# Half-head swaps of the rotary embedding: eight ScalarE copies become eight SBUF to SBUF transfers issued by GpSimd

**Profiler page.** The page is one execution under the profiler, slowest core; times in us unless marked ns, Lnnn a source line. Parts: engine busy times, 40 slices in busy tenths (PEclk is TensorE's granted clock), DMA queues, the critical chain, the costliest instruction groups (busy, mean ns, idle before and its releaser), DMA issues.

```text
span 415.2 us, 7419 instructions; the slowest of 8 cores (410.0 to 415.2 us)
## 1 busy us (share of the span) xinstructions
PE 380.4 (92%) x3055; PEld 371.8 (90%) x3055; DVE 260.1 (63%) x355; ACT 218.1 (53%) x369; POOL 57.4 (14%) x57
## 2 busy tenths in 40 slices
PE   7848970999999999999899999999999999999991
PEld 5848970999998999999899999999999999999991
DVE  3435449677678675589975884366635664376843
ACT  4455991248665655534565653365434643456530
POOL 0000378040010000075321000000000000000330
PEclk9996996799999999999999999999999999999997
DMA  7989621444443544544564566545753567545402
GB/s 192 341 220 336 204 93 51 153 154 152 153 151 103 154 153 152 180 148 159 172 215 145 204 199 215 196 128 179 251 167 141 183 191 234 154 153 161 144 2 101
DMA packets 20193, 70.40 MB, mean 170 GB/s; under 512 B 2240, under 2 KB 2624, under 8 KB 20160
## 3 DMA queue, kind: packets, MB, share of 16 engines
q1 hardware_dynamic: 20160, 69.94, 52.4%
HBM read 68.88 MB, written 1.05 MB: 168 GB/s over the span
## 4 chain that ended last, share of the span: by engine, by line
PE 74%; DVE 4%; POOL 2%; issue 1%; ACT 1%; POOLq 0%; DVEq 0%
PE PS L242 23%; PE PS L244 22%; PE PS L243 22%; DVE M_lo L756 1%; POOL z_raw L1096 1%; PE PS L287 1%; POOL z_raw L1094 1%; DVE M_lo L981 1%; DVE z_raw L975 1%; PE PS L281 1%; PE PS L338 1%; PE PS L283 1%; PE PS L282 1%; PE PS L353 1%; PE PS L390 1%
## 5 line engine op out<-in xcount | busy, mean ns | idle before, releaser
L744 DVE TENSOR_TENSOR W_lo<-RAW,W_hi 128x1024 fp32r<-128x1024 f32 x118 | 148.3, 1259 | 44.7 <-ACT W_hi L516 42.5
L516 ACT ACTIVATE W_hi<-RAW 128x1024 fp32r<-128x1024 f32 x118 | 124.6, 1056 | 95.6 <-PE PS L244 75.6
L242 PE MATMUL PS<-H_hi,W_hi 128*128 128x256 f32 (+1 forms) x528 | 154.6, 293 | 10.4 <-ACT q_raw L543 7.5
L243 PE MATMUL PS<-H_lo,W_hi 128*128 128x256 f32 (+1 forms) x528 | 152.3, 288 | 0.0
L244 PE MATMUL PS<-H_hi,W_lo 128*128 128x256 f32 (+1 forms) x528 | 152.2, 288 | 0.0
L242 PEld LDWEIGHTS PS<-H_hi,W_hi 128*128 128x128 f32 x528 | 103.6, 196 | 15.2 <-ACT q_raw L543 7.9
L243 PEld LDWEIGHTS PS<-H_lo,W_hi 128*128 128x128 f32 x528 | 103.6, 196 | 0.0
L244 PEld LDWEIGHTS PS<-H_hi,W_lo 128*128 128x128 f32 x528 | 103.6, 196 | 0.0
L242 PE MATMUL PS<-M_hi,W_hi 128*128 128x256 f32 x208 | 59.3, 285 | 1.5 <-DVE M_lo L981 1.2
L243 PE MATMUL PS<-M_lo,W_hi 128*128 128x256 f32 x208 | 58.8, 283 | 0.0
L244 PE MATMUL PS<-M_hi,W_lo 128*128 128x256 f32 x208 | 58.8, 283 | 0.0
(11 more groups left out here) (155 smaller groups left out, 358.4 us busy)
## 6 DMA issues: line engine op xcount, KB each, us to landing
RAW<-weights SPq DMA_DIRECT2D x118, 512.0 KB, 3.5
G<-rows SPq DMA_DIRECT2D x5, 512.0 KB, 13.0
RAW<-weights SPq DMA_DIRECT2D x4, 256.0 KB, 8.5
mem_x<-memT SPq DMA_DIRECT2D x2, 512.0 KB, 13.3
yT<-G SPq DMA_DIRECT2D x4, 256.0 KB, 2.6
XC<-xT SPq DMA_DIRECT2D x2, 320.0 KB, 8.8
C<-small SPq DMA_DIRECT2D x1, 640.0 KB, 15.0
XC<-xT SPq DMA_DIRECT2D x1, 480.0 KB, 5.7
```

Source lines behind the costliest of these rows:

```text
L242: pe.matmul(out, wh, hi, start=start, stop=False, skip_group_check=shared)
L243: pe.matmul(out, wh, lo, start=False, stop=False, skip_group_check=shared)
L516: act.activation(W_hi[s % W_SLOTS][:], RAW[s % RAW_SLOTS][:], ACT.Copy).then_inc(sig["w_hi"], 1)
L744: dve.tensor_tensor(W_lo[s % W_SLOTS][:], RAW[s % RAW_SLOTS][:], f32(W_hi[s % W_SLOTS][:]), ALU.subtract)\
```

**Old kernel.**

| what | value |
|---|---|
| median of three runs | 417.46 us |
| profiled execution: time / span of its slowest core (core 1) | 417.04 us / 415.2 us |
| spans of the eight cores | 410.0 to 415.2 us |
| mean granted TensorE clock of core 1 | 0.969 |
| busy: PE / DVE / ACT / POOL | 380.4 / 260.1 / 218.1 / 57.4 us |
| 48 to 60 us: busy ACT / PE / DVE, of 12.0 us | 11.73 / 11.88 / 4.21 us |
| 60 to 73.4 us: busy PE / DVE / POOL, of 13.4 us | 0.03 / 13.40 / 11.43 us |
| L756 `M_lo` (128x256), eight times: shortest / median / longest | 474 / 1997 / 2570 ns |

**Reference program.**

```python
def rope(x, positions):                       # keys: 2 heads, queries: 8 heads
    ...
    x1 = x[..., :half]; x2 = x[..., half:]    # half = 32
    return jnp.concatenate([x1 * cos - x2 * sin, x2 * cos + x1 * sin], axis=-1)

h = rms_norm(x, attn_norm_g[l])
q_a, k_a, v_a, z_b, q_m = jnp.split(h @ w_in[l], IN_SPLITS, axis=-1)
o_a = swa_sink_attention(rope(q_a), rope(k_a), v_a, swa_sinks[l])
o_b = spatial_gating(jax.nn.gelu(z_b), ...)
k_m, v_m = jnp.split(rms_norm(mem, mem_norm_g[l]) @ w_mem_kv[l], 2, axis=-1)
o_m = memory_cross_attention(q_m, k_m, v_m)
gates = jax.nn.sigmoid(h @ w_gate[l] + b_gate[l])
x = x + merged(gates, o_a, o_b, o_m) @ w_out[l]
x = x + jnp.square(relu(rms_norm(x, ffn_norm_g[l]) @ w_ff1[l])) @ w_ff2[l]
return rms_norm(x, final_norm_g)
```

**Modification.** The copies of 32 partitions each on ScalarE are dropped. GpSimd issues a transfer in place of each: four for the keys as soon as they are evicted, ahead of its power for the x rows, and four for the queries (32 partitions x 1024 elements each) after that power. The waits of the rotary products count 16 for each transfer.

```diff
@@ scalar
-            def rotate(dst, src, j, name):
-                o = 32 * (j ^ 1)
-                act.activation(dst[32 * j:32 * j + 32, :], src[o:o + 32, :], ACT.Copy).then_inc(name, 1)
             slot(5)
-            act.wait_ge(sig["act_evicted"], 1)
-            for j in range(4):
-                rotate(k_rot, k_raw, j, sig["k_rotated"])
-            act.wait_ge(sig["act_evicted"], 5)
             slot(6)
-            rotate(q_rot, q_raw, 0, sig["q_rotated"])
-            rotate(q_rot, q_raw, 1, sig["q_rotated"])
             slot(7)
             for j in range(MT):
                 square_rows(3 + j, ST_MEM_MS + j, sig["mem_sum"], j)
             act.wait_ge(sig["mem_sum"], MT)
             mean_square(st[:, ST_MEM_MS:ST_MEM_MS + MT], ST_MEM_MS, MT, sig["mem_ms"])
-            rotate(q_rot, q_raw, 2, sig["q_rotated"])
-            rotate(q_rot, q_raw, 3, sig["q_rotated"])
             slot(8)
@@ gpsimd
             pool.wait_ge(sig["power_set"], 1)
+            def rotate(dst, src, name):
+                for j in range(4):
+                    o = 32 * (j ^ 1)
+                    pool.dma_start(dst[32 * j:32 * j + 32, :], src[o:o + 32, :]).then_inc(name, 16)
+
+            pool.wait_ge(sig["act_evicted"], 1)
+            rotate(k_rot, k_raw, sig["k_rotated"])
             pool.wait_ge(sig["x_ms"], 1)
             power(st[:, ST_RSTD:ST_RSTD + 3], st[:, ST_MS:ST_MS + 3], 3, sig["x_rstd"])
+            pool.wait_ge(sig["act_evicted"], 5)
+            rotate(q_rot, q_raw, sig["q_rotated"])
...
-            pool.wait_ge(sig["k_rotated"], 4)
+            pool.wait_ge(sig["k_rotated"], 4 * 16)
...
-            pool.wait_ge(sig["q_rotated"], 4)
+            pool.wait_ge(sig["q_rotated"], 4 * 16)
```

**Estimate beforehand.** The prediction took TensorE's 13.5 us wait for mem_rows as the bound around the change: 6.5 us gained less 0.8 for transfers, about 5.7, giving 411.8 us, between 409.0 and 415.8.

**After the run.** About level: a run takes 0.46% less time than it did.

The ratio of the time after to the time before is 0.9954, 95% interval 0.9934 to 0.9975: faster by 0.46%, which of 417.7 us is 1.9 us. The executions compared took 415.4 to 416.5 us. The forecast was 411.8 us and a gain of 5.7 us: the direction came out, and a third of the size.

The account below looks back on a forecast made before the run.

Parts of the forecast that it names:

- The forecast's 6.5 us: Gain before the transfers' charge: mem_rows, which TensorE waits for, ends at 66 to 67 us instead of 73.0.
- TensorE stands for `mem_rows`, and what is won there stays: TensorE's longest wait, 13.5 us, is for mem_rows; behind the memory strips its own work bounds it, so the gain stays.
- GpSimd's products start 2.8 us earlier: With 6.25 us of copies off ScalarE, the memory mean square comes near 51.5 us, not 54.3, and GpSimd's rotary products follow.
- The transfers cost 0.5 to 1 us: 0.66 MB among the weight loads, about 2 us of DMA time; the keys' quarter falls on loads TensorE waits for.
- The six `M_lo` subtractions ahead of `mem_rows` slip in behind GpSimd's short key products: VectorE meets three short key products before the long query products; mem_rows comes at 66 to 67 us, 6 to 7 earlier.
- GpSimd's own cost of issuing: GpSimd's time over its eight transfer issues: no charge in the sum, named only as a possible way to a slower end.
- The way to a slower end: Slow issues or queued transfers make rotary products collide with all six subtractions, loads 2 us late: about 419.5 us; slower 0.10.

**Why the gain was a third of the forecast.**

The kernel after is 1.9 us faster (ratio 0.9954) where 5.7 were forecast. The main cause: the copy `mem_rows`, for which TensorE waits before the memory strips, ends only when GpSimd has run out of products, 17.9 us after ScalarE has made the memory's mean square, for which that row of products waits. Taking copies off ScalarE shortens this stretch little, and moves the mean square by only 0.7 us in the mean of the eight cores, because the new transfers hold back the weights that ScalarE converts ahead of it.

The forecast's 6.5 us were 2.8 for the earlier mean square and, as the rest, 3.7 for a shorter stretch behind it; 0.8 came off for the transfers. Counted from ScalarE's COS operation, the last thing ahead of the dropped copies, the mean square came at 9.4 us instead of 10.1, transfers included: 0.7 us in place of 2.0. The stretch fell from 19.05 us to 17.9: 1.2 us in place of 3.7.

- **TensorE stands for `mem_rows`, and what is won there stays: right.** TensorE stood 13.5 us for `mem_rows` before and 11.3 us after, on the slowest core. From the end of `mem_rows` to the last instruction the cores took 341.2 to 342.4 us before and 341.2 to 342.8 after. The time from COS to the end of `mem_rows` fell by 1.9 us, the gain in time.
- **GpSimd's products start 2.8 us earlier: not with the transfers, but without them.** They follow the mean square, which moved by 0.7 us in the mean. With the transfers left out, and with them the swap, it moved by just the 2.8 us (to 7.3). What took the rest is the next point.
- **The transfers cost 0.5 to 1 us: mis-sized.** The forecast had about 2 us of DMA time for all, and let only the keys' quarter fall on loads that are waited for. In the profile after, all eight took 2.9 us of the sixteen engines (0.7% of 413.6 us). It was the queries' 0.5 MB, at 38 to 48 us, that took 2.2 us of them just when strips 9 to 11 were to land, and ScalarE, freed of its copies, stood 3.1 us for these weights on the slowest core. With the transfers added to the kernel before, the time grew by 1.6 us; with them left out of the changed kernel it fell by 0.35%, 1.5 us. (The intervals of the last two ratios, 0.9954 and 0.9919, just overlap; the mean square's 2.1 us, from 9.4 to 7.3, do not rest on them.) What the keys' transfers cost is not seen: COS came at 42.0 us before and 42.3 after in the mean, and on the single cores anywhere from 39 to 45.
- **The six `M_lo` subtractions ahead of `mem_rows` slip in behind GpSimd's short key products, so that `mem_rows` comes at 66 to 67 us instead of 73: the step that failed.** It was worth 3.7 of the 6.5 us, and brought 1.2. `M_hi`, which the subtractions need, did start 3.0 us earlier in the mean (5.1 without the transfers), and the first three subtractions did meet the short products: 4.48 us in place of 6.87. But the forecast looked at six blocked instructions, and in the changed kernel eight are blocked: the weight subtraction of strip 12 took 2.58 us there (1.22 alone), and the copy itself 2.42 us (0.28 alone). They pass one for each GpSimd instruction, so that all of GpSimd's row, the three gelu operations too, lies ahead of the end of the copy. In the two kernels without ScalarE's copies in which the gelu operations were free to start, with and without the transfers, the stretch was 17.9 us; in the two with the copies, where GpSimd stood 1.15 us for a VectorE eviction first, it was 19.0 to 19.1. With the gelu operations of the changed kernel held until `mem_rows` was written, and nothing else altered, it was 13.3 us, and the kernel took 411.9 to 412.7 us, 6.9 us less than before.
- **GpSimd's own cost of issuing, put at nothing: right.** The eight issues took 2.25 and 2.02 us, in time in which GpSimd was idle before; the transfers landed 5 to 9 us after their issue, ahead of the products at 55 us.
- **The way to a slower end** was that slow issues or queued transfers make the rotary products late while the weight loads come 2 us late: the late loads did happen, the late products did not.

The Trainium skill, page "SBUF — State Buffer", section "SBUF: two separate sides", says that VectorE and GpSimd share a pair of ports under an exclusive lock: an instruction of VectorE in a two-port mode, or with two SBUF inputs while GpSimd's reads SBUF, waits out a GpSimd instruction that has started, and the other way round. The trace agrees: M_lo with two SBUF inputs took 1.9 us each in the second group of three (5.76 us) against 0.47 us at its shortest, while the two evictions from PSUM among them took 0.43 us each. The copy `mem_rows`, which has one SBUF input, was held too (2.42 us); in which mode it ran no run here shows.

**What to carry to other kernels.**

When two engines block each other instruction by instruction, as VectorE and GpSimd did here, count the instructions of the blocked one, all of them, against those of the other: here the end was set by how many had to pass, not by how long each takes alone. An instruction that others wait for should not share a stretch with a run of multiplies that nobody waits for yet; one wait that held those back brought 5.0 us here, more than the copies' removal. And before work moves from an engine to the DMA, look at which loads land in that stretch, for the engine that is set free may stand for just those, as ScalarE did here (3.1 us).

**What the runs showed of the hardware.**

A GpSimd issue of a transfer of 32 partitions took 0.5 to 0.8 us, while the landing of the queries' 128 KB took 7.3 us in the median beside the weights. Transfers within SBUF took from the loads. With the transfers added to the kernel before, ScalarE converted strip 9 only 0.8 to 3.1 us after the start of COS, on each of the eight cores behind a wait for its weights, where it was 0.45 us before. In the 10 us from 7 ahead of COS to 3 behind it, a megabyte of weights took 2.9 us of the sixteen engines' time in the kernel before and 3.0 in the one with neither copies nor transfers, but 3.3 in the changed kernel and 3.2 with copies and transfers, in the mean of the cores: about a tenth more beside the transfers. The Trainium skill, page "DMA: Bandwidth & Descriptors", section "Issuing engines are not separate DMA queues", says that transfers of all issuing engines run on the same sixteen DMA engines and interleave; the 2.13 us that ScalarE stood for strip 9 on the slowest core of the changed kernel agree.
